# Modulation weights as four column groups of 256 columns, with the last two chunks placed in the second norm

## Chip, cores and metric

One Trainium2 chip, all eight NeuronCores of it. Each core runs the same program on its own 128 latent tokens and 32 context tokens, with the keys and values that these need; no core waits for another. The metric is device microseconds of the slowest core.

## What is computed

One layer of a diffusion backbone, in float32. The part that the change touches is the modulation: two conditioning vectors (`c` for the latent tokens, `c_ctx` for the context) go through one matrix of 1024 x 6144 and give a shift, a scale and a gate for each of two sub-layers.

```python
def _modulation(cond, w_mod, b_mod):
    m = jax.nn.silu(cond) @ w_mod + b_mod
    return jnp.split(m[:, None, :], N_MOD, axis=-1)
...
    shift1, scale1, gate1, shift2, scale2, gate2 = mod
    h = _rmsnorm(x, norm1_g) * (1 + scale1) + shift1
    u = h @ w_in
    q, k, v, p_in, c_in, g_in = _split_in(u)
...
    merged = gates[:, :, 0] * y_a + gates[:, :, 1] * y_b + gates[:, :, 2] * y_c
    x = x + gate1 * (merged @ w_out)
    h2 = _rmsnorm(x, norm2_g) * (1 + scale2) + shift2
    a, b = jnp.split(h2 @ w_gu, 2, axis=-1)
    x = x + gate2 * ((jax.nn.silu(a) * b) @ w_down)
```

`y_a` is neighbourhood attention with all context keys, `y_b` a pooling mixer, `y_c` a convolution mixer. `gate2`, columns 5120 to 6143 of the matrix, is needed only in the last residual.

## The kernel before

**The stream of weights.** All weights lie in HBM as a list of 172 units (`UNITS`) of 128 x 1024 floats, 512 KB each, in the order in which SyncE (SP) loads them. A ring `w_raw` of six slots takes them; from `U_LATE` on four slots `w_raw_late` join it, in the place of V, once the last product with V is done (`valued`). A load waits until the unit that had its slot before has been used (line 362).

**Two kinds of units.** Most units are split: ScalarE (ACT) rounds the unit to `w_hi` (line 785), VectorE (DVE) makes the rest `w_lo` (line 1039), both in rings of four, and TensorE (PE) multiplies `w_hi` with both halves of the rows and `w_lo` with the upper one. Modulation and branch ("mix") units are plain: PE reads them from their slot, and the slot is free when PE is done (`unit_done`).

**Modulation.** The matrix is cut into twelve chunks of 512 columns, a chunk into four units of two 128-row tiles (`mod_unit`, line 436). The stationary operand is `silu_c_stack`, 32 columns of which two are the conditioning vectors; the weights stream past it, 512 columns at a time, in plain float32, which the trace shows as two passes for a matmul. Tile k goes to column group k mod 4 of the array, so a unit has two groups, the next unit the other two, and each of the four groups adds up two tiles. Then ACT copies the 128 x 512 sums to `mod_rows` (line 801), PE turns them in four transposes (`mod_turn`, line 444), and DVE adds the four groups with one reduce and then the bias (`mod_sum`, lines 1050 and 1054).

**The order on PE.** Sums of squares for the first norm (line 453); chunks 0 and 1, which hold what the first four of eight k-tiles of the normed rows need; three V units together with chunks 2 and 3 between them (`kv_together`, line 467); chunk 4; then eight iterations of the loop over V and K units, each with its products, a chunk (5 to 10), the turn of the chunk before and the turn of V (lines 513 and 515). After that Q and the mixers' inputs (lines 529 and 544), a stage in which gate products, scores (line 559), softmax, transposes and the products of probabilities and values (line 608) interleave; the branch products (line 646); the output projection with the second norm's sums of squares (line 662); the up and the down products (lines 418 and 419). Chunk 11 lies in four pieces around the output projection: one unit ahead of it, one ahead of its last two sums of squares, two behind. The kernel then waits there for the second norm (root on ACT line 909, reciprocal on DVE line 1253, rows on DVE and GpSimd, halves on lines 1011 and 1369). Chunk 11 is turned ahead of the third pair of up units.

**What sets the order.** Nothing is scheduled: each engine runs its own list, as the code writes it, and the engines meet at semaphores. `unit_done` counts PE's units, and since PE doesn't make them in the order in which they are loaded, a table (`FIRST`) gives each one's place in PE's order.

Of the kernel before, what the change touches and what calls it, by code (L numbers as in the profile page):

```python
# [100 lines left out]
FIRST = {u: n for n, u in enumerate([unit for q in range(EARLY) for unit in chunk(q)] +  # L101
                                    [unit for n in range(2 * PAIRS) for unit in [KV[n]] + (chunk(EARLY + n) if EARLY + n < CHUNKS - 1 else [])])}
UNITS += [("q", i, 0) for i in range(PAIRS)]
UNITS += [("pool", 0, 0), ("pool", 1, 0), ("glu_gate", 0, 0), ("glu", 0, 0), ("glu_gate", 1, 0), ("glu", 1, 0)]
UNITS += [("gate", m, b) for m in range(KD) for b in range(3)]
UNITS += [("mix", m, 0) for m in range(KD)]
UNITS += [("mod", CHUNKS - 1, 0)] + [("out", m, 0) for m in range(KD)] + [("mod", CHUNKS - 1, r) for r in range(1, 4)]
# [5 lines left out]
assert sorted(AT[unit] for unit in FIRST) == list(range(len(FIRST)))  # L113
# [13 lines left out]
U_LATE = U_MIX - 3  # L127
RAW_SLOT = [u % RAW for u in range(NU)]
for _u in range(U_LATE, NU):
    _v = (_u - U_LATE) % (RAW + LATE)  # L130
    RAW_SLOT[_u] = (U_LATE + _v) % RAW if _v < RAW else _v
RAW_USE = [RAW_SLOT[:u].count(RAW_SLOT[u]) for u in range(NU)]
RAW_BEFORE = [max((w for w in range(u) if RAW_SLOT[w] == RAW_SLOT[u]), default=None) for u in range(NU)]

# [30 lines left out]
def build(nc, arrays):  # L165
# [4 lines left out]
    with ExitStack() as ctx:  # L170
# [34 lines left out]
        mod_rows = sb("mod_rows", [P, 512])  # L205
# [46 lines left out]
        yc = sb("conv_out", [P, 2, NO], F32, at + 4 * 2 * NO)  # L252
        hid = sb("hidden_hi_lo", [P, HT, 2 * NO], FR, at)
# [24 lines left out]
        const_in, x_in, raw_in = sem("const_in"), [sem(f"x_in{n}") for n in range(4)], [sem(f"raw_in{n}") for n in range(RAW + LATE)]  # L278
# [51 lines left out]
        def raw_of(u):  # L330
            n = RAW_SLOT[u]
            return raw[:, n, :] if n < RAW else late[:, n - RAW, :]

        def done(u):

            return unit_done, FIRST.get(UNITS[u], u) + 1
# [9 lines left out]
        def bank_of(kind, n):  # L346
            return {"kv": 2 * (n % 3), "mod": 6 + n % 2 if n < CHUNKS - 1 else 1, "own": 4 + n % 2, "out": 3 + n % 2, "down": 2 + n % 2}[kind]
# [3 lines left out]
        with nc.Block() as block:  # L351

            @block.sync
            def _(sp):
                def load(u):

                    before = RAW_BEFORE[u]
                    if before is not None:
                        sp.wait_ge(*(low_at(before) if is_split(before) else done(before)))
                    if u == U_LATE + RAW:  # L360
                        sp.wait_ge(valued, PAIRS)
                    sp.dma_start(raw_of(u), d["weights"][u]).then_inc(raw_in[RAW_SLOT[u]], 16)
# [45 lines left out]
            def _(pe):  # L408
# [12 lines left out]
                def mod_unit(q, r):  # L421
                    u = AT["mod", q, r]
                    pe.wait_ge(*raw_at(u))
                    if r == 0 and q >= 2:

                        pe.wait_ge(mod_read, q - 1)
                    if r == 0 and q == CHUNKS - 1:
# [105 lines left out]
                def mixer_unit(kind, t):  # L533
# [3 lines left out]
                    if kind == "pool":  # L537
                        pe.wait_ge(mod_read, CHUNKS - 1)
# [170 lines left out]
                for n in range(2 * PAIRS):  # L709
# [4 lines left out]
                    if EARLY + n < CHUNKS - 1:  # L714
                        for r in range(4):
                            mod_unit(EARLY + n, r)
                    if EARLY + n - 1 < CHUNKS - 1:
# [36 lines left out]
                mod_unit(CHUNKS - 1, 0)  # L754
# [22 lines left out]
            def _(act):  # L777
# [19 lines left out]
                def copy_mod(q):  # L797
# [3 lines left out]
                    nc.scalar.activation(mod_rows[:, :], ps[:, bank_of("mod", q), :], ACT.Copy).then_inc(mod_copied, 1)  # L801
# [136 lines left out]
                for n in range(2 * PAIRS):  # L938
# [10 lines left out]
                    if EARLY + n < CHUNKS - 1:  # L949
                        copy_mod(EARLY + n)  # L950
# [63 lines left out]
                copy_mod(CHUNKS - 1)  # L1014
                for j in range(HT):
# [5 lines left out]
                    if j:  # L1021
                        hidden_upper(j - 1)
                for v in range(HT):
# [10 lines left out]
            def _(dve):  # L1034
# [9 lines left out]
                def mod_sum(q):  # L1044
# [4 lines left out]
                    turned_ = ps[:, bank_of("mod", q), :].rearrange("p (t a n) -> p t n a", a=GROUPS, n=GROUP)[:, :, 0:2, :]  # L1049
                    nc.vector.tensor_reduce(m, turned_, AX, ALU.add).then_inc(mod_read, 1)  # L1050
# [242 lines left out]
                for n in range(2 * PAIRS):  # L1293
# [4 lines left out]
                    if EARLY + n - 1 < CHUNKS - 1:  # L1298
# [81 lines left out]
                for j in range(HT):  # L1380
# [10 lines left out]
                    if j == 3:  # L1391
                        mod_sum(CHUNKS - 1)
# [214 lines left out]
```

## Time and profile before

| what | value |
|---|---|
| median of 3 runs | 435.9 us (435.44 to 438.49) |
| the profiled execution | 436.74 us |
| its span on the slowest core, core 0 | 434.8 us |
| spans of the eight cores | 425.9 to 434.8 us |
| PE busy | 394.5 us, 91% |
| DVE busy | 295.0 us, 68% |
| ACT busy | 217.5 us, 50% |
| moved by DMA | 98.95 MB, 228 GB/s |

The time of an execution is that of the slowest core and holds about 2 us beside the span, which reaches from the first to the last instruction. All views below are of core 0 of that execution where no other core is named; times in them count from the start of the span. PE overlaps its weight loads (PEld) with matmuls.

### The profile page before, as it was taken

How to read it: one execution, taken by the hardware profiler on the slowest of the kernel's cores; microseconds unless marked ns; L12 is line 12 of the kernel's file. 1: busy time of each engine (PE TensorE's matmuls, PEld its weight loads, DVE VectorE, ACT ScalarE, POOL GpSimd, SP SyncE). 2: the span in 40 equal slices, each digit the busy share in tenths (PEclk: the TensorE clock that was granted, in tenths of full speed). 3: DMA queues.
4: the chain of work that ended last, by engine and by line, in shares of the span. 5: the costliest groups of instructions: out<-in, count | busy, mean ns of one | idle time of the engine just before them, and what ended most of it. 6: DMA issues, size and time to landing. Idle time of an engine off the chain costs nothing.

```text
span 434.8 us, 7419 instructions; the slowest of 8 cores (425.9 to 434.8 us)
## 1 busy us (share of the span) xinstructions
PE 394.5 (91%) x2852; PEld 360.0 (83%) x2852; DVE 295.0 (68%) x522; ACT 217.5 (50%) x387; POOL 128.1 (29%) x164
## 2 busy tenths in 40 slices
PE   0566999999999999898799998979999999999993
PEld 0214576688899999898799997969999999999992
DVE  0486551322247749898888489879989988867763
ACT  4416152322246553655566636576566665665530
POOL 0000023000020019999800002633654454422210
PEclk9995999999999999999999999989999999999998
DMA  7999789976967829654341899675887888868001
GB/s 182 332 266 308 232 317 295 301 275 229 289 246 230 266 75 319 197 172 164 125 151 44 245 344 340 233 284 203 264 285 264 264 265 253 250 220 304 5 2 60
DMA packets 32131, 98.95 MB, mean 228 GB/s; under 512 B 4576, under 2 KB 8800, under 8 KB 32096
## 3 DMA queue, kind: packets, MB, share of 16 engines
q1 hardware_dynamic: 30944, 96.64, 68.3%
q10 hardware_dynamic: 1152, 1.84, 1.3%
q8 instruction: 23, 0.38, 0.4%
q14 instruction: 12, 0.10, 0.1%
HBM read 97.68 MB, written 0.79 MB: 226 GB/s over the span
## 4 chain that ended last, share of the span: by engine, by line
PE 74%; DVE 12%; DMA 6%; ACT 4%; issue 2%; SPq 0%; DVEq 0%; ACTq 0%
PE ps L418 25%; PE ps L467 14%; PE ps L419 10%; PE ps L436 5%; PE ps L529 5%; DVE w_lo L1039 4%; DMA w_raw<-weights_dram 4%; PE ps L544 3%; PE ps L646 3%; DMA x<-xT_dram 2%; PE ps L530 2%; PE ps L545 2%; PE ps L453 2%; ACT w_hi L785 1%; PE ps L444 1%
## 5 line engine op out<-in xcount | busy, mean ns | idle before, releaser
L1039 DVE TENSOR_TENSOR w_lo<-w_raw,w_hi 128x1024 fp32r<-128x1024 f32 x85 | 105.6, 1249 | 29.1 <-ACT w_hi L785 28.8
L785 ACT ACTIVATE w_hi<-w_raw 128x1024 fp32r<-128x1024 f32 x85 | 88.1, 1054 | 31.8 <-PE ps L419 16.6
L418 PE MATMUL ps<-h_hi_lo,w_hi 128*128 128x320 f32 x352 | 92.4, 350 | 2.7 <-DVE h_hi_lo L1369 2.7
L419 PE MATMUL ps<-h_hi_lo,w_lo 128*128 128x160 f32 x352 | 83.6, 238 | 0.0
L418 PEld LDWEIGHTS ps<-h_hi_lo,w_hi 128*128 128x128 f32 x352 | 66.8, 190 | 3.8 <-issue 3.5
L419 PEld LDWEIGHTS ps<-h_hi_lo,w_lo 128*128 128x128 f32 x352 | 68.1, 193 | 0.0
L529 PE MATMUL ps<-x_mixers_hi_lo,w_hi 128*128 128x320 f32 x224 | 61.2, 353 | 0.0
L467 PE MATMUL ps<-x_hi_lo,w_hi 128*128 128x352 f32 x256 | 54.8, 337 | 3.0 <-DVE x_hi_lo L1066 3.0
L530 PE MATMUL ps<-x_mixers_hi_lo,w_lo 128*128 128x160 f32 x224 | 53.6, 239 | 0.0
L467 PEld LDWEIGHTS ps<-x_hi_lo,w_hi 128*128 128x128 f32 x256 | 43.9, 195 | 7.8 <-issue 7.0
L418 PE MATMUL ps<-hidden_hi_lo,w_hi 128*128 128x320 f32 x176 | 46.2, 348 | 0.0
L1039 DVE TENSOR_TENSOR w_lo<-w_raw_late,w_hi 128x1024 fp32r<-128x1024 f32 x31 | 38.5, 1241 | 9.4 <-ACT w_hi L785 9.1
L530 PEld LDWEIGHTS ps<-x_mixers_hi_lo,w_lo 128*128 128x128 f32 x224 | 43.7, 195 | 0.0
L529 PEld LDWEIGHTS ps<-x_mixers_hi_lo,w_hi 128*128 128x128 f32 x224 | 43.1, 192 | 0.2
L419 PE MATMUL ps<-hidden_hi_lo,w_lo 128*128 128x160 f32 x176 | 41.5, 236 | 0.0
L785 ACT ACTIVATE w_hi<-w_raw_late 128x1024 fp32r<-128x1024 f32 x31 | 32.3, 1054 | 14.3 <-PE ps L419 14.2
L436 PE MATMUL ps<-w_raw,silu_c_stack 128*32 128x512 f32 x192 | 30.6, 617 | 4.4 <-DMA w_raw<-weights_dram 4.4
L419 PEld LDWEIGHTS ps<-hidden_hi_lo,w_lo 128*128 128x128 f32 x176 | 33.6, 191 | 0.0
L418 PEld LDWEIGHTS ps<-hidden_hi_lo,w_hi 128*128 128x128 f32 x176 | 33.0, 187 | 0.0
L1489 POOL TENSOR_TENSOR up_rows<-up_rows 128x160 f32<-128x160 f32 x22 | 17.9, 813 | 49.7 <-DVE up_rows L1094 49.7
L467 PE MATMUL ps<-x_hi_lo,w_lo 128*128 128x352 f32 x128 | 31.9, 332 | 0.0
L1479 POOL TENSOR_SCALAR x_normed<-x_own,gain 128x128 f32<-128x128 f32 (+1 forms) x16 | 11.5, 727 | 56.1 <-DVE x_own L1244 56.1
(187 smaller groups left out, 674.7 us busy)
## 6 DMA issues: line engine op xcount, KB each, us to landing
w_raw<-weights_dram SPq DMA_DIRECT2D x137, 512.0 KB, 5.8
w_raw_late<-weights_dram SPq DMA_DIRECT2D x35, 512.0 KB, 5.1
x<-xT_dram SPq DMA_DIRECT2D x4, 832.0 KB, 11.1
bias<-rpb_dram ACTq DMA_DIRECT2D x8, 224.0 KB, 3.7
x_own<-xT_dram SPq DMA_DIRECT2D x1, 640.0 KB, 4.9
yT_dram<-x_normed SPq DMA_DIRECT2D x4, 160.0 KB, 2.1
past_k<-past_kT_dram SPq DMA_DIRECT2D x1, 512.0 KB, 9.2
v<-past_v_dram SPq DMA_DIRECT2D x2, 128.0 KB, 6.4
```

The lines of the kernel that those rows point to most:

```text
L418: mm(out[:, 0:2 * NO], wh, rows[:, 0:2 * NO], start=first, stop=False)
L419: return mm(out[:, 0:NO], wl, rows[:, 0:NO], start=False, stop=last)
L436: m = mm(ps[at:at + GROUP, bank_of("mod", q), :], stack[:, k, :], raw_of(u)[:, 512 * x:512 * (x + 1)], start=(k < GROUPS), stop=(k >= KD - ...
L467: m = mm(ps[:, bank + c, 0:HALF_T], w, X[:, a, k, EX + c * HALF_T:EX + (c + 1) * HALF_T], start=(k == 0 and part_ == 0), stop=(k == KD - 1 ...
L529: mm(out.rearrange("p (a n) -> p a n", a=2), wh, xm[:, k, :, 0:NO], start=(k == 0), stop=False)
L530: m = mm(out[:, 0:NO], wl, xm[:, k, 0, 0:NO], start=False, stop=(k == KD - 1))
L544: mm(out[:, 0:MT], wh, xm[:, k, a, :], start=(k == 0 and a == 0), stop=False)
L646: m = mm(ps[:, bank + b, 0:NO], raw_of(u)[:, tile(k)], rows[:, i, :], start=(i == 0), stop=(i == n - 1))
L785: nc.scalar.activation(hi[:, slot(u), :], raw_of(u), ACT.Copy).then_inc(hi_ready, 1)
L1039: nc.vector.tensor_tensor(lo[:, slot(u), :], raw_of(u), hi[:, slot(u), :].bitcast(F32), ALU.subtract).then_inc(lo_ready, 1)
L1479: m = nc.gpsimd.tensor_scalar(xn2[:, k, a:b], x1[:, k, a:b], gain[:, 1, k, j:j + 1], 0.0, ALU.mult, ALU.add)
L1489: nc.gpsimd.tensor_tensor(rows[:, 3, :], rows[:, 0, :], rows[:, 1, :], ALU.mult).then_inc(up_step, 1)
```

## The change

1. A modulation unit becomes four matmuls of 256 columns, one in each column group: tile x and half of the columns `half` go to group 2x + half. All four units of a chunk add into the same four groups. The sums take 128 x 256, so ACT copies 256 columns, PE turns them with two transposes, and DVE adds two groups for each half, with two reduces.
2. Chunk 10 leaves the loop over V and K, and chunk 11's first unit its place ahead of the output projection: the eight units of both chunks now lie in the second norm, two ahead of the last two sums of squares, six behind (`PAUSE`). They are turned ahead of the second and the fourth pair of up units.
3. The first six of them (`KEPT`) get slots of their own, `w_raw_kept`, in the space of K. SP loads them ahead of the branch units, after the last score (`scored`). The last two go through the rings. `RAW_SLOT` is counted without the six, and `MADE_AT` takes the place of `FIRST` for all units.

```diff
+K_CHUNKS = CHUNKS - 2
-    UNITS += [KV[_n]] + (chunk(EARLY + _n - 1) if EARLY + _n - 1 < CHUNKS - 1 else [])
+    UNITS += [KV[_n]] + (chunk(EARLY + _n - 1) if EARLY + _n - 1 < K_CHUNKS else [])
...
+PAUSE = chunk(CHUNKS - 2) + chunk(CHUNKS - 1)
+KEPT = 6
...
+UNITS += PAUSE[:KEPT]
 UNITS += [("mix", m, 0) for m in range(KD)]
-UNITS += [("mod", CHUNKS - 1, 0)] + [("out", m, 0) for m in range(KD)] + [("mod", CHUNKS - 1, r) for r in range(1, 4)]
+UNITS += [("out", m, 0) for m in range(KD)] + PAUSE[KEPT:]
...
-U_LATE = U_MIX - 3
+U_LATE = U_MIX - KEPT - 3
+HELD = {AT[unit]: n for n, unit in enumerate(PAUSE[:KEPT])}
...
-        mod_rows = sb("mod_rows", [P, 512])
+        mod_rows = sb("mod_rows", [P, 2 * P])
...
+        kept = sb("w_raw_kept", [P, KEPT, KD * P], F32, at + 4 * 4 * NO)
...
+                    if u in HELD:
+                        sp.wait_ge(scored, HEADS)
...
                     for x in range(2):
-                        k = 2 * r + x
-
-                        at = GROUP * (k % GROUPS)
-                        m = mm(ps[at:at + GROUP, bank_of("mod", q), :], stack[:, k, :], raw_of(u)[:, 512 * x:512 * (x + 1)],
-                               start=(k < GROUPS), stop=(k >= KD - GROUPS), tile_position=(0, at))
+                        for half in range(2):
+                            at = GROUP * (2 * x + half)
+                            w = slice(512 * x + 256 * half, 512 * x + 256 * (half + 1))
+                            m = mm(ps[at:at + GROUP, bank_of("mod", q), 0:2 * P], stack[:, 2 * r + x, :], raw_of(u)[:, w],
+                                   start=(r == 0), stop=(r == 3), tile_position=(0, at))
...
-                    for n in range(4):
+                    for n in range(2):
                         m = nc.tensor.transpose(ps[:, bank_of("mod", q), tile(n)], mod_rows[:, tile(n)], ident[:, :])
...
-                mod_unit(CHUNKS - 1, 0)
                 for m_ in range(KD):
                     out_unit(m_)
...
-                mod_unit(CHUNKS - 1, 1)
+                mod_unit(CHUNKS - 2, 0)
+                mod_unit(CHUNKS - 2, 1)
                 sum_own(KD - 2, x1_squared, x1_summed)
                 sum_own(KD - 1, x1_squared, x1_summed)
-                mod_unit(CHUNKS - 1, 2)
-                mod_unit(CHUNKS - 1, 3)
+                mod_unit(CHUNKS - 2, 2)
+                mod_unit(CHUNKS - 2, 3)
+                for r in range(4):
+                    mod_unit(CHUNKS - 1, r)
                 up_first()
                 for j in range(1, HT):
-                    if j == 2:
-                        mod_turn(CHUNKS - 1)
+                    if j in (1, 3):
+                        mod_turn(CHUNKS - 2 + j // 2)
...
-                    nc.scalar.activation(mod_rows[:, :], ps[:, bank_of("mod", q), :], ACT.Copy).then_inc(mod_copied, 1)
+                    nc.scalar.activation(mod_rows[:, :], ps[:, bank_of("mod", q), 0:2 * P], ACT.Copy).then_inc(mod_copied, 1)
...
-                    nc.vector.tensor_reduce(m, turned_, AX, ALU.add).then_inc(mod_read, 1)
+                    for half in range(2):
+                        done_ = nc.vector.tensor_reduce(mod[:, first + 2 * half:first + 2 * half + 2, :], turned_[:, half, :, 0:2, :], AX, ALU.add)
+                    done_.then_inc(mod_read, 1)
```

PE's list around the second norm, before: `x_squared` are the sums of squares, `merged_hi_lo` the output projection, `h_hi_lo` the up products.

```order
L419 MATMUL ps<-merged_hi_lo,w_lo 128x160
L662 MATMUL ps<-x_squared,ones 128x160
L436 MATMUL ps<-w_raw,silu_c_stack 32x512 x2
L662 MATMUL ps<-x_squared,ones 128x160 x2
L436 MATMUL ps<-w_raw,silu_c_stack 32x512 x4
L418 MATMUL ps<-h_hi_lo,w_hi 128x320
```

The same place in the changed kernel, whose lines count from its own file.

```order
L442 MATMUL ps<-merged_hi_lo,w_lo 128x160
L686 MATMUL ps<-x_squared,ones 128x160
L460 MATMUL ps<-w_raw_kept,silu_c_stack 32x256 x8
L686 MATMUL ps<-x_squared,ones 128x160 x2
L460 MATMUL ps<-w_raw_kept,silu_c_stack 32x256 x16
L460 MATMUL ps<-w_raw_late,silu_c_stack 32x256 x4
L460 MATMUL ps<-w_raw,silu_c_stack 32x256 x4
L441 MATMUL ps<-h_hi_lo,w_hi 128x320
```

One unit (two matmuls of 512 columns) ahead of the sums became two units (eight of 256), and two units behind them became six.

SP's list of loads from the middle of the gate units to the first late slots, before; `new_k` and `new_v` are written out, the 14 are gate and branch units.

```order
L362 DMA w_raw<-weights_dram 128x1024 x6
L398 DMA new_kT_dram<-new_k 128x4x32
L400 DMA new_vT_dram<-new_v 128x4x32
L362 DMA w_raw<-weights_dram 128x1024 x14
L362 DMA w_raw_late<-weights_dram 128x1024 x4
```

And in the changed kernel.

```order
L385 DMA w_raw<-weights_dram 128x1024 x6
L421 DMA new_kT_dram<-new_k 128x4x32
L423 DMA new_vT_dram<-new_v 128x4x32
L385 DMA w_raw<-weights_dram 128x1024 x11
L385 DMA w_raw_kept<-weights_dram 128x1024 x6
L385 DMA w_raw<-weights_dram 128x1024 x3
L385 DMA w_raw_late<-weights_dram 128x1024 x4
```

The six kept loads stand between the last gate units and the first three branch units.

## Rows read from the trace of the kernel before

**Rows 1.** Cores: span of each and its mean granted TensorE clock.

```profile
core 0: 434.8 us, clock 0.972
...
core 2: 425.9 us, clock 0.987
```

**Rows 2.** By stretch: busy us and instructions per engine, then clock, DMA share, GB/s.

```profile
38.90:45.10 6.20, 6.18 (x22) 5.39 (x26) 6.02 (x9) 3.83 (x7) 0.00 (x0) 0.50 0.96 287
45.10:84.10 39.00, 38.26 (x251) 25.79 (x244) 14.79 (x34) 11.04 (x23) 5.89 (x9) 1.00 0.89 283
84.10:132.50 48.40, 48.40 (x322) 43.40 (x323) 16.26 (x34) 13.78 (x27) 2.70 (x2) 1.00 0.78 263
132.50:243.00 110.50, 105.42 (x850) 103.61 (x849) 87.63 (x182) 66.01 (x137) 51.78 (x73) 0.98 0.54 171
...
287.00:427.00 140.00, 139.90 (x1074) 139.41 (x1074) 112.24 (x169) 85.04 (x131) 53.02 (x52) 0.99 0.66 219
...
287.00:289.00 2.00, 1.96 (x9) 1.79 (x9) 1.80 (x7) 1.52 (x6) 0.52 (x1) 0.60 0.98 377
```

**Rows 3.** Chain of waits in order, from 30 to 40: start us, us, what.

```profile
24.34 7.77 DMA w_raw<-weights_dram
...
32.16 1.95 PE ps L436 x4
...
34.12 0.60 ACT mod_rows L801
...
34.77 1.13 PE ps L444 x4
...
35.93 0.20 DVE mod L1050
```

**Rows 4.** Chain of waits in order, in the K/V stage.

```profile
74.87 8.09 DMA w_raw<-weights_dram
83.01 1.05 PE ps L436 x4
...
114.11 1.85 PE ps L436 x16
...
124.31 0.44 PE ps L444 x4
```

**Rows 5.** Timeline around the second norm, PE and ACT.

```profile
281.58 1.05 PE L436 MATMUL ps<-w_raw,silu_c_stack 128*32 128x512 f32 x4
...
283.31 1.07 PE L436 MATMUL ps<-w_raw,silu_c_stack 128*32 128x512 f32 x8
...
287.04 0.38 PE L418 MATMUL ps<-h_hi_lo,w_hi 128*128 128x320 f32 x1 [2.66 <-DVE h_hi_lo L1369]
...
292.15 0.58 ACT L801 ACTIVATE mod_rows<-ps 128x512 f32<-128x512 f32 x1
```

**Rows 6.** Weight loads of modulation: timeline rows, and all (ns min/median/max).

```profile
92.99 0.16 PEld L436 LDWEIGHTS ps<-w_raw,silu_c_stack 128*32 128x32 f32 x8 [0.22 <-issue]
93.44 0.13 PEld L436 LDWEIGHTS ps<-w_raw,silu_c_stack 128*32 128x32 f32 x4 [0.30 <-issue]
93.87 0.13 PEld L436 LDWEIGHTS ps<-w_raw,silu_c_stack 128*32 128x32 f32 x4 [0.30 <-issue]
...
L436 PEld LDWEIGHTS ps<-w_raw,silu_c_stack x192: 106/109/154, 22.9 to 283.4; 128*32 128x32 f32 x192
```

**Rows 7.** Chain of waits: products of probabilities and values, two column groups.

```profile
237.06 1.46 PE ps L608 x24
```

**Rows 8.** Gate and query products: core 0, then core 2 (first and last start).

```profile
L529 PE MATMUL ps<-x_mixers_hi_lo,w_hi x224: 308/347/549, 132.3 to 242.6; 128*128 128x320 f32 x112
...
L529 PE MATMUL ps<-x_mixers_hi_lo,w_hi x224: 308/347/417, 126.0 to 233.7; 128*128 128x320 f32 x112
```

**Rows 9.** Loads of SP in their timeline; scores on PE (ns, first and last start).

```profile
208.07 18.91 SPq L362 DMA_DIRECT2D w_raw<-weights_dram  x6
...
L559 PE MATMUL ps<-k_hi,q_lo x8: 365/365/546, 164.5 to 215.7; 128*128 128x448 f32 x8
```

More of the change, by code:

```diff
@@ L98 @@
 for _n in range(TOGETHER, 2 * PAIRS):
-    UNITS += [KV[_n]] + (chunk(EARLY + _n - 1) if EARLY + _n - 1 < CHUNKS - 1 else [])
-FIRST = {u: n for n, u in enumerate([unit for q in range(EARLY) for unit in chunk(q)] +
-                                    [unit for n in range(2 * PAIRS) for unit in [KV[n]] + (chunk(EARLY + n) if EARLY + n < CHUNKS - 1 else [])])}
+    UNITS += [KV[_n]] + (chunk(EARLY + _n - 1) if EARLY + _n - 1 < K_CHUNKS else [])
+MADE = [unit for q in range(EARLY) for unit in chunk(q)]
+for _n in range(2 * PAIRS):
+    MADE += [KV[_n]] + (chunk(EARLY + _n) if EARLY + _n < K_CHUNKS else [])
+PAUSE = chunk(CHUNKS - 2) + chunk(CHUNKS - 1)
+KEPT = 6
 UNITS += [("q", i, 0) for i in range(PAIRS)]
@@ L112 @@
 AT = {unit: u for u, unit in enumerate(UNITS)}
-assert sorted(AT[unit] for unit in FIRST) == list(range(len(FIRST)))
+MADE += [unit for unit in UNITS[len(MADE):] if unit[0] in ("mix", "out")] + PAUSE
+MADE += UNITS[len(MADE):]
+assert sorted(AT[unit] for unit in MADE) == list(range(NU))
+MADE_AT = {unit: n for n, unit in enumerate(MADE)}
 U_KV = AT["v", 0, 0]
@@ L123 @@
 AHEAD = RING - 1
-U_LATE = U_MIX - 3
[L128 to L131, printed above, removed]
+U_LATE = U_MIX - KEPT - 3
+HELD = {AT[unit]: n for n, unit in enumerate(PAUSE[:KEPT])}
+RAW_SLOT = []
+for _u in range(NU):
+    _v = sum(w not in HELD for w in range(_u))
+    if _u in HELD:
+        _s = RAW + LATE + HELD[_u]
+    elif _u < U_LATE:
+        _s = _v % RAW
+    else:
+        _s = (_v - U_LATE) % (RAW + LATE)
+        _s = (U_LATE + _s) % RAW if _s < RAW else _s
+    RAW_SLOT.append(_s)
 RAW_USE = [RAW_SLOT[:u].count(RAW_SLOT[u]) for u in range(NU)]
 RAW_BEFORE = [max((w for w in range(u) if RAW_SLOT[w] == RAW_SLOT[u]), default=None) for u in range(NU)]
+U_LATE_SLOT = RAW_SLOT.index(RAW)
 STEP_GATES = (3, 2, 2, 2, 2, 2, 2, 2, 3, 4)
@@ L277, in build @@
         sem = lambda name: ctx.enter_context(nc.semaphore(name))
-        const_in, x_in, raw_in = sem("const_in"), [sem(f"x_in{n}") for n in range(4)], [sem(f"raw_in{n}") for n in range(RAW + LATE)]
+        const_in, x_in, raw_in = sem("const_in"), [sem(f"x_in{n}") for n in range(4)], [sem(f"raw_in{n}") for n in range(RAW + LATE + KEPT)]
         mix_in, past_in, pv_in, bias_in, own_in = sem("mixer_consts_in"), sem("past_k_in"), sem("past_v_in"), [sem("bias_in0"), sem("bias_in1")], sem("x_own_in")
@@ L331, in raw_of @@
             n = RAW_SLOT[u]
-            return raw[:, n, :] if n < RAW else late[:, n - RAW, :]
+            return raw[:, n, :] if n < RAW else late[:, n - RAW, :] if n < RAW + LATE else kept[:, n - RAW - LATE, :]
         def done(u):
-            return unit_done, FIRST.get(UNITS[u], u) + 1
+            return unit_done, MADE_AT[UNITS[u]] + 1
         def low_at(u):
@@ L346, in bank_of @@
         def bank_of(kind, n):
-            return {"kv": 2 * (n % 3), "mod": 6 + n % 2 if n < CHUNKS - 1 else 1, "own": 4 + n % 2, "out": 3 + n % 2, "down": 2 + n % 2}[kind]
+            return {"kv": 2 * (n % 3), "mod": 6 + n % 2 if n < K_CHUNKS else 2 - n % 2, "own": 4 + n % 2, "out": 3 + n % 2, "down": 2 + n % 2}[kind]
         MIXER_BANK = {("pool", 0): 6, ("pool", 1): 7, ("glu_gate", 0): 0, ("glu", 0): 1, ("glu_gate", 1): 2, ("glu", 1): 3}
@@ L426, in mod_unit @@
                         pe.wait_ge(mod_read, q - 1)
-                    if r == 0 and q == CHUNKS - 1:
+                    if r == 0 and q >= K_CHUNKS:
                         pe.wait_ge(mix_read, KD - 1)
@@ L1013, in _ @@
                 load_table(5, ACT.Sigmoid)
-                copy_mod(CHUNKS - 1)
+                copy_mod(CHUNKS - 2)
                 for j in range(HT):
@@ L1022, in _ @@
                         hidden_upper(j - 1)
+                    if j == 1:
+                        copy_mod(CHUNKS - 1)
                 for v in range(HT):
```

20 lines of the change are left out of this document (11 added, 9 removed).

## The prediction

> **What bounds the kernel now.** I read the cores first: core 0 is the slowest, core 2 ends 8.9 us sooner with the same program [rows 1]. The table by stage shows why the modulation matters. From 45.1 to 84.1 TensorE is busy 38.26 of 39.0 us and from 84.1 to 132.5 all 48.4, so in the K/V stage each instruction taken from it is worth its length; from 132.5 to 243 DVE (87.63 of 110.5) and ACT share the path; from 287 to 427 it is TensorE again, 139.90 of 140.0 [rows 2]. From 38.9 to 45.1 it runs at the lower of its two levels, 1.2 GHz (0.50) [rows 2]. In the chain of waits three places belong to modulation units: at the start the last unit of chunk 1 lands at 32.11 and a unit of two matmuls, a copy, four transposes and a reduce follow one after another [rows 3]; at 83.01 the same with chunk 7, after a DMA of 8.09 us; and from 114.11 chunk 10 with its transposes [rows 4].
>
> **The change part by part.** The sum is made on the profiled execution, 436.74 us (span 434.8); the median of the runs shown is 435.9, 0.84 below it, so the forecast for the median is the sum taken from 435.9.
>
> *Column groups.* A unit has two tiles of 512 columns in two groups; it becomes four matmuls of 256 columns in four. A full chunk takes 1.85 us for 16 passes [rows 4], and a unit that comes alone 1.05 for its four [rows 5]: each group works by itself, so the chunk is four passes in each group, the lone unit two, and loads of later passes begin 0.43 us apart, the length of one [rows 6]. Halving the columns in twice the groups leaves a full chunk as it is and makes the lone unit half as long: at 83.01 it saves 0.43; at 32.16, at half clock, half of the streaming in 1.95 us, 0.85 [rows 3, 4].
>
> The price is twice as many passes, 32 for a chunk. From below: nothing, or a little less than nothing, if the loads hide as now, when eight weight loads take 0.16 us together and lie under a pass [rows 6]. From above: if each of the 32 loads stood alone with the 0.109 us that it lasts, 3.5 us for a chunk instead of 1.85 [rows 6]. The nearest row is the product of probabilities and values: 24 passes of 128 columns in two column groups in 1.46 us, 122 ns for a pass in its group [rows 7]; a pass of 512 columns takes 430, so 128 would be 107.5, and some 15 ns come on top. With four more passes in each group of a chunk that is 0.06 us, for the eight chunks 2 to 9 in the K/V stage 0.45. I take this, since it is the row that comes nearest in form, and keep 0 and 13.2 (8 times 1.65) as ends. The Trainium skill (TensorEngine Tiling (Array Packing), Instruction Overhead) says that a matmul carries some 60 cycles whatever its columns are. Paid one after another, 16 more of these are an estimated 0.4 us for a chunk by that page, 3.2 for eight, and the sum would be -2.8 instead of -5.5. By that rule, the trace agrees only in that a short pass costs something: 15 ns in its group, not 25 in a row.
>
> *Half the rows to turn.* Two transposes for four: one turn is 0.44 us [rows 4], so 0.22 less, and at the start, at half clock, some 0.45 of the 1.13 [rows 3]. ACT copies 256 columns, not 512: between 0 and half of its 0.60, I take 0.20; it matters at the start alone. DVE reduces twice: +0.17 there after the 0.20 of one [rows 3]; elsewhere it has idle time in the K/V stage.
>
> *Start:* -0.85 - 0.20 - 0.45 + 0.17 = -1.33. Units finish one by one rather than in pairs, so SP can reuse a slot up to 0.43 us sooner, both before chunk 1 and before chunk 7; the DMA queue is nearly full there, I take -0.2 each (0 to -0.4).
>
> *K/V stage:* turns 2, 3 and 4 save 0.66; turn 5 lies in the wait for chunk 7 and saves nothing; chunk 7 saves 0.43; turns 6 to 9 save 0.88. Chunk 10 goes away: 1.85, and its turn, 0.44 [rows 4]. What is late next: nothing on TensorE's side, which has weights ahead; four loads fewer stand in SP's queue before Q's weights. With -0.4 for the slots and +0.45 for the passes the stage and the start together give -1.33 - 0.40 - 0.66 - 0.43 - 0.88 - 2.29 + 0.45 = -5.54.
>
> *The stage from 132.5 to 243* starts earlier and keeps its length: on core 0 gate and query products run from 132.3 to 242.6, 110.3 us, on core 2, which arrives 6.3 us sooner, from 126.0 to 233.7, 107.7 [rows 8]. Into it come six loads of 0.5 MB, which wait for the last score and stand in SP's queue ahead of the first mixer weights. The last scores run at 215.7; SP's six loads there go out from 208.07 to 226.98, one for every 3 us [rows 9]. They go between the third and the fourth of these. The queue has room: 3 MB at 283 GB/s, as from 45.1 to 84.1 [rows 2], are 11 us; even after the last load of that run they would be over at 238, and the mixers start at 243. Cost 0; without that room, up to the 11 us of their transfer. The unit taken from ahead of the output projection costs nothing now either: what follows waits for DVE's merged rows.
>
> *The pause of the second norm.* Before, one unit stands ahead of the last two sums of squares (1.05 us from 281.58), two behind (1.07 from 283.31), and TensorE then waits 2.66 us for the normed rows, to 287.04 [rows 5]. Now two units stand ahead, in twice the groups: the same 1.05, at most 0.1 more. Six stand behind: six times 0.43 and 0.2 of filling, 2.8 us, over at 286.2, so 0.8 us before the rows are there. From above: at half clock 5.4 us, +1.6. From below: the clock, at 0.60 from 287 to 289 now [rows 2], may stay up, -0.3, because ACT's table load and the copy at 292.15 [rows 5] come before the next products anyway. The turn moves from unit pair 2 to 1 and 3, two halves for one whole. 0 in all, DVE's two more reduces hidden under TensorE's 140 us.
>
> **Sum:** 436.74 - 5.5 = 431.2; against the median, 435.9 - 5.5 = 430.4, and I write 430.3.
>
> **The rivals.** *The feed sets the pace.* If the loads land at 32.11 and 82.96 as before, whatever was saved up to then is lost in the wait for chunk 7; what is left is 0.43 + 0.88 + 2.29 - 0.1 = 3.5, 432.4. For it: in that stage 283 GB/s, the chain's 8.09 us of DMA. Against: these loads are issued when TensorE frees a slot, so they move with it [rows 4].
>
> *The middle stage gives it back.* DVE and ACT pace it; if something with a fixed date did (a bias load, the pooling chain), up to all would be lost, 435.9. Against: [rows 8], where the earlier core stays earlier.
>
> *The clock comes back sooner.* The 6.2 us at half clock from 38.9 [rows 2] cost 3.1; products that begin 1.5 us earlier and without a gap may get half of that, 428.7. For it: core 2, where the products begin earlier, has 0.987 overall, core 0 0.972 [rows 1]. Against: these rows show one return of the clock, and not what it came by.
>
> *Short passes cost more, in a row.* If the 15 ns of [rows 7] are paid by the four groups one after another, 16 more passes are 0.24 us for a chunk and 1.9 for eight instead of 0.45: -4.1, 431.8. For it: the product of [rows 7] has two groups, not four. Against: eight loads within 0.16 us [rows 6]. The Trainium skill's TensorEngine Tiling (Array Packing), Instruction Overhead, speaks for this case, and with its own figure puts it at an estimated 433.1.
>
> *Slower: the weight loads become the bound.* One mechanism: 32 loads of 32 columns queue up behind each other instead of under the passes. At the full 0.109 us each it costs 13.2 us in the K/V stage, 435.9 - 6.0 + 13.2 = 443.1; it decides from 0.75 us more for a chunk (6.0 over eight). For it: a load lasts half of what a pass of 256 columns will. Against: again the 0.16 us.
>
> **How the numbers follow.** Forecast 0.52 (its own range 428.6 to 432.0), feed 0.16, short passes 0.08, middle stage 0.07, clock 0.12, weight loads 0.05. A measurement of this kernel can tell about 1% from no change, that is 431.5 and 440.3. Faster by over 1%: 0.47 of the forecast's 0.52, the clock's 0.12 and 0.03 of the short passes', 0.62; slower 0.05; within, the rest, 0.33. The range reaches down past the clock's case, to 427.6, and up over the feed's, to 434.4; most of the middle stage's case and the slower one stay outside, a little over 1 in 10, and some of the lower edge.
>
> **What would show it right or wrong.** In the changed profile: a lone unit of 0.62 us at full clock; a full chunk of 1.75 to 1.95 (over 2.3 the loads have become the bound); turns of 0.22; K/V products beginning about 1.5 us sooner after chunk 1's landing and ending 5 to 6 us sooner; the kept loads issued between 212 and 221 with no gap at the mixers; the last modulation unit over before the first up product, with the wait for the normed rows still there. A K/V stage that is shorter by less than 3 us, a middle stage longer by 2, or up products that begin after a modulation unit would make it wrong.

## The result, and the profile after

The changed kernel takes 430.84 us in the median of four runs, the kernel before 436.77 beside it: a ratio of 0.987, 95% interval 0.983 to 0.992. Two later comparisons with the same kernel gave 0.990 (0.982 to 0.997) and 0.986 (0.983 to 0.989). The forecast was 430.3. In some executions the cores of a die ran at a lower clock and took longer; the medians and ratios here and below leave these out. The profiled execution took 428.89, against 436.74 before.

The cores of the changed kernel, its slowest and the one that was fastest before [rows 1]:

```profile
core 0: 427.1 us, clock 0.977
...
core 2: 424.1 us, clock 0.977
```

To see where 6 us went I cut every core's span at five instructions on TensorE: the first K/V product, the first query product, the first and the last branch product, and the first up product. From the first to the last branch product it is 17.29 us in all kernels. Means over the eight cores, us, one execution each (three of the changed kernel, two of the version with both edits):

| kernel | start | K/V stage | middle stage | last branch product to first up product | from there on |
|---|---|---|---|---|---|
| before | 36.89 | 92.28 | 109.13 | 26.86 | 148.21 |
| changed | 36.09 | 87.96 | 109.07 | 27.60 | 147.54 |
| groups alone | 36.42 | 90.48 | 110.05 | 26.86 | 148.28 |
| place alone | 37.10 | 89.99 | 109.84 | 27.68 | 148.19 |
| before, unit behind | 36.68 | 93.18 | 109.78 | 27.56 | 148.03 |
| none kept | 36.23 | 87.89 | 109.64 | 34.63 | 146.96 |
| four kept | 35.85 | 88.18 | 108.98 | 27.47 | 147.47 |
| unit ahead | 35.44 | 87.59 | 109.32 | 26.87 | 147.43 |
| unit twice | 36.38 | 88.26 | 109.76 | 26.86 | 147.59 |
| turn in the pause | 35.57 | 87.54 | 109.12 | 27.23 | 147.43 |
| both edits | 36.17 | 87.51 | 109.63 | 26.86 | 147.45 |

The start and the K/V stage give the gain; the output projection gives 0.74 us back, from the first up product on 0.67 are gained. Together that is 5.1 us on the mean of the cores; the time, which is that of the slowest core, fell by 5.9. The first two columns vary by 2 to 7 us from core to core, the fourth is the same to 0.05 us wherever the clock stays up, so it shows small effects that a whole time doesn't.

The chain of waits at the start, core 0, start us, us, what [rows 3]:

```profile
24.14 7.87 DMA w_raw<-weights_dram
...
32.05 1.12 PE ps L460 x8
...
33.20 0.39 ACT mod_rows L827
...
33.63 0.70 PE ps L468 x2
...
34.36 0.25 DVE mod L1079 x2
...
37.41 5.17 PE ps L491 x18
```

The unit went from 1.95 to 1.12 us, the copy from 0.60 to 0.39, the turn from 1.13 to 0.70, the sum from 0.20 to 0.25. The load lands 0.06 us sooner than before.

The chain in the K/V stage [rows 4]:

```profile
71.43 8.08 DMA w_raw<-weights_dram
...
79.55 0.64 PE ps L460 x8
80.19 0.37 PE ps L468 x2
...
88.97 1.86 PE ps L460 x32
...
101.47 0.37 PE ps L468 x2
...
109.60 0.22 PE ps L468 x2
```

A full chunk is 32 passes in 1.86 us, before 16 in 1.85; the lone unit of chunk 7 0.64, before 1.05; a turn 0.22 with nothing draining ahead of it, before 0.44. Chunk 10 is gone from here.

The stretches, columns as before [rows 2]:

```profile
37.40:42.60 5.20, 5.19 (x22) 4.97 (x26) 5.20 (x8) 3.67 (x7) 0.00 (x0) 0.57 1.02 350
42.60:78.90 36.30, 35.34 (x330) 26.99 (x330) 15.92 (x39) 10.43 (x25) 5.89 (x9) 1.00 0.94 297
78.90:124.90 46.00, 45.38 (x337) 42.62 (x334) 16.06 (x36) 12.65 (x26) 2.70 (x2) 1.00 0.75 241
124.90:234.50 109.60, 104.34 (x850) 102.19 (x848) 87.39 (x182) 65.84 (x137) 51.81 (x73) 1.00 0.63 205
252.00:256.90 4.90, 2.95 (x22) 2.57 (x20) 4.06 (x7) 3.77 (x5) 0.00 (x0) 1.00 0.98 345
256.90:260.20 3.30, 3.30 (x17) 3.30 (x15) 3.27 (x6) 1.79 (x5) 0.65 (x1) 0.50 1.04 339
...
279.50:427.00 147.50, 139.41 (x1076) 138.30 (x1076) 115.89 (x180) 85.70 (x134) 53.39 (x53) 0.99 0.64 212
```

The K/V products begin with 5.2 us at a mean clock of 0.57, where before 6.2 us ran at 0.50. And there is a new row: 256.90 to 260.20, TensorE fully busy at 0.50, that is at 1.2 GHz, the lower of its two levels. It is the start of the output projection, where before no core's clock fell. The timeline of TensorE there, core 0:

```profile
255.15 0.42 PE L441 MATMUL ps<-merged_hi_lo,w_hi 128*128 128x320 f32 x1 [1.30 <-DVE merged_hi_lo L1070]
...
256.29 0.42 PE L441 MATMUL ps<-merged_hi_lo,w_hi 128*128 128x320 f32 x1 [0.65 <-DVE w_lo L1067]
...
257.28 0.55 PE L441 MATMUL ps<-merged_hi_lo,w_hi 128*128 128x320 f32 x1
```

And core 3 of the same execution:

```profile
254.64 0.42 PE L441 MATMUL ps<-merged_hi_lo,w_hi 128*128 128x320 f32 x1 [1.31 <-DVE merged_hi_lo L1070]
...
255.78 0.41 PE L441 MATMUL ps<-merged_hi_lo,w_hi 128*128 128x320 f32 x1 [0.65 <-DVE w_lo L1067]
...
258.54 0.39 PE L441 MATMUL ps<-merged_hi_lo,w_hi 128*128 128x320 f32 x1 [0.48 <-DVE residual_rows L1124]
```

Both wait for the last merged rows and for split weights. On core 0 the products then take 0.55 us in place of 0.35 for 3.4 us, on core 3 they don't. Core 3's stretch there, columns as above:

```profile
256.60:260.00 3.40, 2.92 (x23) 2.76 (x22) 3.36 (x7) 2.07 (x4) 0.95 (x1) 1.00 0.99 325
```

Core 0 needs 27.78 us from the last branch product to the first up product, core 3 26.86. Five of eight cores fall here, one of them twice as long (29.28 us).

The timeline around the second norm's pause, TensorE of core 0 [rows 5]:

```profile
274.09 1.07 PE L460 MATMUL ps<-w_raw_kept,silu_c_stack 128*32 128x256 f32 x16
...
275.83 1.93 PE L460 MATMUL ps<-w_raw_kept,silu_c_stack 128*32 128x256 f32 x32
277.58 0.61 PE L460 MATMUL ps<-w_raw_late,silu_c_stack 128*32 128x256 f32 x8
278.02 0.61 PE L460 MATMUL ps<-w_raw,silu_c_stack 128*32 128x256 f32 x8
279.56 0.38 PE L441 MATMUL ps<-h_hi_lo,w_hi 128*128 128x320 f32 x1 [0.93 <-DVE h_hi_lo L1399]
...
285.09 0.44 PE L468 MATMUL ps<-ident,mod_rows 128*128 128x128 f32 x2 [0.46 <-ACT mod_rows L827]
```

The eight units fill most of the wait for the normed rows, 0.93 us of it is left of 2.66, and on seven of eight cores the clock now stays up here, where before it fell on all (0.60 from 287 to 289 on core 0 [rows 2]). Core 0 now, columns as above:

```profile
280.00:282.00 2.00, 1.83 (x12) 1.36 (x11) 1.83 (x8) 1.68 (x8) 0.03 (x1) 1.00 0.51 176
282.00:284.00 2.00, 2.00 (x17) 2.00 (x18) 1.80 (x8) 1.98 (x7) 0.00 (x0) 1.00 0.94 360
```

The kept loads go out where they were expected, in SP's timeline [rows 9]:

```profile
210.57 4.39 SPq L385 DMA_DIRECT2D w_raw_kept<-weights_dram  x6
```

### The profile page after: what moved, and what is told of

It is laid out like the page before. It is cut to its first block, busy times and chain, and to the rows that moved or that the text cites. A ratio compares the mean times of both kernels' runs of the same rounds, so it can differ in the third digit from the quotient of the medians.

```text
span 427.1 us, 7767 instructions; the slowest of 8 cores (423.1 to 427.1 us)
## 1 busy us (share of the span) xinstructions
PE 385.3 (90%) x3020; PEld 360.2 (84%) x3020; DVE 295.3 (69%) x534; ACT 215.0 (50%) x387; POOL 128.5 (30%) x164
## 4 chain that ended last, share of the span: by engine, by line
PE 71%; DVE 13%; DMA 8%; ACT 5%; issue 2%; SPq 0%; DVEq 0%; ACTq 0%
PE ps L441 25%; PE ps L491 13%; PE ps L442 10%; DMA w_raw<-weights_dram 5%; PE ps L553 4%; DVE w_lo L1067 4%; PE ps L460 3%; PE ps L568 3%; PE ps L670 3%; DMA x<-xT_dram 2%; PE ps L554 2%; PE ps L477 2%; PE ps L569 2%; ACT w_hi L811 2%; PE ps L686 1%
## 5 line engine op out<-in xcount | busy, mean ns | idle before, releaser
L1067 DVE TENSOR_TENSOR w_lo<-w_raw,w_hi 128x1024 fp32r<-128x1024 f32 x88 | 109.3, 1248 | 27.6 <-ACT w_hi L811 26.9
L811 ACT ACTIVATE w_hi<-w_raw 128x1024 fp32r<-128x1024 f32 x88 | 91.4, 1055 | 34.5 <-PE ps L442 20.4
L441 PE MATMUL ps<-h_hi_lo,w_hi 128*128 128x320 f32 x352 | 91.2, 346 | 1.1 <-DVE h_hi_lo L1399 0.9
L442 PEld LDWEIGHTS ps<-h_hi_lo,w_lo 128*128 128x128 f32 x352 | 67.1, 191 | 0.0
L553 PE MATMUL ps<-x_mixers_hi_lo,w_hi 128*128 128x320 f32 x224 | 59.9, 348 | 0.2 <-DVE gates L1124 0.2
L554 PEld LDWEIGHTS ps<-x_mixers_hi_lo,w_lo 128*128 128x128 f32 x224 | 42.8, 191 | 0.0
L553 PEld LDWEIGHTS ps<-x_mixers_hi_lo,w_hi 128*128 128x128 f32 x224 | 42.1, 188 | 0.6 <-issue 0.3
L1067 DVE TENSOR_TENSOR w_lo<-w_raw_late,w_hi 128x1024 fp32r<-128x1024 f32 x28 | 34.8, 1242 | 8.5 <-ACT w_hi L811 8.4
L811 ACT ACTIVATE w_hi<-w_raw_late 128x1024 fp32r<-128x1024 f32 x28 | 29.2, 1055 | 12.0 <-PE ps L442 12.0
L460 PE MATMUL ps<-w_raw,silu_c_stack 128*32 128x256 f32 x328 | 22.7, 396 | 6.0 <-DMA w_raw<-weights_dram 5.9
```

The lines of the kernel that those rows point to most:

```text
L441: mm(out[:, 0:2 * NO], wh, rows[:, 0:2 * NO], start=first, stop=False)
L442: return mm(out[:, 0:NO], wl, rows[:, 0:NO], start=False, stop=last)
L460: m = mm(ps[at:at + GROUP, bank_of("mod", q), 0:2 * P], stack[:, 2 * r + x, :], raw_of(u)[:, w], start=(r == 0), stop=(r == 3), tile_posit ...
L553: mm(out.rearrange("p (a n) -> p a n", a=2), wh, xm[:, k, :, 0:NO], start=(k == 0), stop=False)
L554: m = mm(out[:, 0:NO], wl, xm[:, k, 0, 0:NO], start=False, stop=(k == KD - 1))
L811: nc.scalar.activation(hi[:, slot(u), :], raw_of(u), ACT.Copy).then_inc(hi_ready, 1)
```

## The experiments

Theory A: the gain has two sources that add up, the column groups and chunk 10's place. Theory B: the unit that left the gap ahead of the output projection had held TensorE's clock there. Theory C: behind the pause the wait for copied rows and the turn are on the path.

**Groups alone.** The kernel before with these edits of the change only, and the copy and the sum that go with them:

```diff
                     for x in range(2):
...
+                        for half in range(2):
+                            at = GROUP * (2 * x + half)
...
-                    for n in range(4):
+                    for n in range(2):
                         m = nc.tensor.transpose(ps[:, bank_of("mod", q), tile(n)], mod_rows[:, tile(n)], ident[:, :])
```

> The kernel before with the four column groups alone (modulation units as four passes of 256 columns, rows of 256 columns, two transposes, two reductions); chunks 10 and 11 stay in their old places. Theory A (two independent sources: the column groups shorten the start, the lone units and the turns; chunk 10 leaves the K/V stage by itself): against the kernel before, the start -0.9 (the K/V products begin that much sooner), the K/V stage -2.9 (nine turns of -0.22 each and the lone units of chunk 7), the lone unit ahead of the output projection -0.4; together about -4.2 us, 432.6 us. Chunk 10 still costs 1.86 us in the K/V stage, the granted clock does not fall at the start of the output projection, and it still falls in the second norm's pause. Rival R1 (the gain of the change is the place of the two chunks, the groups only shift waits for weights): -1 us at most, 436. Rival R2 (short passes cost 15 ns each when the chunk is in a row): a chunk of 2.1 us instead of 1.86.

432.65 us in the median, ratio 0.989 (0.986 to 0.992). The K/V stage is 1.80 us shorter, the start 0.47 (-2.9 and -0.9 expected; one core's K/V stage is 94.53, with 4.2 us of waiting for weights). No core's clock falls at the output projection, all eight need 26.86 us; all eight fall in the pause. Chunk 10 costs what it cost, in the chain of waits:

```profile
108.38 1.86 PE ps L436 x32
...
118.37 0.22 PE ps L444 x2
```

R1 and R2 fall: the groups save something by themselves, and a chunk of 32 passes is no longer than one of 16.

**Place alone.** The changed kernel with the old unit, copy, turn and sum.

```diff
-                        for half in range(2):
-                            at = GROUP * (2 * x + half)
...
+                        at = GROUP * (k % GROUPS)
+                        m = mm(ps[at:at + GROUP, bank_of("mod", q), :], stack[:, k, :], raw_of(u)[:, 512 * x:512 * (x + 1)],
```

> The changed kernel with the old units (two passes of 512 columns, rows of 512 columns, four transposes, one reduction); chunks 10 and 11 in the second norm's pause, six units kept. Theory A: the K/V stage -2.3 us against the kernel before (1.85 of the chunk, 0.44 of its turn), the start as before, the output projection +0 to +1.0 (the granted clock falls at its start on some cores, as in the changed kernel), the pause and the first up products -0.3 to +0.5 (eight units of 0.53 to 1.05 us, of which 2.66 us of waiting hides a part): in all -1 to -2.5 us, about 434.5. Rival R1 (the place is the whole gain): -5 us, 431.5. Rival R3 (the K/V stage waits for weights that come no sooner, so a chunk less there buys nothing): 0, 436.5.

434.46 us, ratio 0.993 (0.990 to 0.996). K/V stage -2.29, against the -2.3 of chunk 10 and its turn, which is closer than cores that lie 2.6 us apart can carry; four of eight cores fall at the output projection (27.68 on the mean, +0.82). Its chunks there:

```profile
92.53 1.85 PE ps L460 x16
94.39 0.59 PE ps L468 x4
```

R1 and R3 fall. Start and K/V stage together are 2.3 us shorter by the groups alone and 2.1 by the place alone, 5.1 by both: two sources that add up, as far as a spread of some us between cores lets one say. Whole times don't settle it: -1.1% and -0.7%, against -1.3% for both, each known to between 0.3 and 0.5%. Place alone has the loss at the output projection in it, groups alone the falls in the pause.

**The kernel before, with its unit behind the output projection.**

```diff
-                mod_unit(CHUNKS - 1, 0)
                 for m_ in range(KD):
                     out_unit(m_)
...
+                mod_unit(CHUNKS - 1, 0)
                 mod_unit(CHUNKS - 1, 1)
```

Its load moves with it, behind those of the output projection.

> The kernel before with one edit: the modulation unit that stood between the branch products and the output projection comes behind the output projection, ahead of the other three (its load behind the loads of the output projection). Theory B (that unit filled a wait, and without it TensorE's granted clock falls there): on some cores the granted clock falls to half for 3.4 us or more at the start of the output projection, and from the last branch product to the first up product these take 27.8 us or more, the cores without a fall 26.8 as before. Rival (the fall in the changed kernel comes from something else that was changed, such as the kept loads that run beside the output projection): no core falls, all of them 26.8 or less.

Six of eight cores fall for 3.4 us and need 27.77 to 27.85 us, the two others 26.87. Core 0 by stretches, columns as above:

```profile
258.00:261.00 3.00, 1.69 (x11) 1.50 (x12) 2.71 (x4) 2.97 (x5) 0.00 (x0) 1.00 0.91 318
261.00:264.00 3.00, 3.00 (x16) 2.95 (x15) 2.96 (x5) 1.66 (x3) 0.93 (x1) 0.54 0.97 269
```

So neither the groups nor the kept loads are needed for the fall; taking that one unit away makes it.

**Unit ahead, and unit twice.** The first puts chunk 10's first unit back into the gap, the second computes it there and once more in the pause.

```diff
                     mix_unit(m_)
+                mod_unit(CHUNKS - 2, 0)
                 for m_ in range(KD):
                     out_unit(m_)
...
-                mod_unit(CHUNKS - 2, 0)
                 mod_unit(CHUNKS - 2, 1)
```

> The changed kernel with the first unit of chunk 10 back between the branch products and the output projection (four passes, 0.64 us; its load is one of the kept ones and is there in time). Theory B (the gap there lets TensorE's granted clock fall): no core falls there, all eight take 26.8 us from the last branch product to the first up product, and the time is 0.5 to 1.0 us below the changed kernel's. Weaker form: 0.64 us of passes, where the kernel before had 1.05, is too little, and some cores still fall: 0 to -0.5 us. Rival (the fall has another cause, the place of this unit doesn't matter): as many cores fall, the same time or +0.3.

> The changed kernel with chunk 10's first unit computed once more, ahead of the output projection, its result thrown away (overwritten in the pause, where all eight units still stand). It tells TensorE's activity from the order of the units. Theory B (what counts is that TensorE has work in that gap): no core's granted clock falls there, 26.9 us from the last branch product to the first up product on all eight. Rival (moving the unit out of the pause is what helped): about half of the cores fall as in the changed kernel, 27.8 us and more.

In both, all eight cores need 26.85 to 26.89 us and none falls. Unit twice, core 0:

```profile
252.14 0.64 PE L460 MATMUL ps<-w_raw_kept,silu_c_stack 128*32 128x256 f32 x8
...
255.29 0.42 PE L441 MATMUL ps<-merged_hi_lo,w_hi 128*128 128x320 f32 x1 [0.54 <-DVE merged_hi_lo L1072]
```

And the stretch behind it, columns as above:

```profile
256.90:260.20 3.30, 2.83 (x23) 2.67 (x22) 3.27 (x6) 1.96 (x5) 0.52 (x1) 1.00 0.93 300
```

The wait for merged rows is 0.54 us, not 1.30: the 0.64 us of passes lie in it and cost nothing. That the result is thrown away makes no difference, so it is TensorE's work in the gap that counts. The whole time of "unit ahead", 430.18 against 430.92 in the same comparison, agrees in sign, within its interval (0.986, 0.982 to 0.990).

**None kept, four kept.** The rest of the eight units comes through the ordinary slots.

```diff
-KEPT = 6
+KEPT = 0
```

and the same with 4.

> The changed kernel with no unit kept in K's place: all eight units of the pause come through the ordinary weight slots, loaded behind those of the output projection. Theory (the kept slots matter: what the pause reads must be there before the output projection ends, because each slot of the ring comes free only as a unit is read): TensorE waits for a DMA in the pause, chunks 10 and 11 end 2 to 6 us later and the up projection begins so much later, 433 to 437 us. Rival (the loads are early enough anyway, the weight queue has room there): the same as the changed kernel within 1 us, 430.8.

> The changed kernel with four kept units in place of six; the other four of the pause come through the ordinary slots. By the run with none kept (ScalarE waits for the up projection's weights behind the units that hold the slots, and the last squares of the norm stand behind that wait): four units in the ring where the kernel before had three, so one load more ahead of the up projection's first, +0 to +2 us from the last branch product to the first up product (27 to 30 us). Rival (each unit in the ring costs its share of the 7 us that the eight cost, 3.5 us for the four less the two that the changed kernel has, 1.7): 29.5 us on all cores.

Without kept units one execution took 439.72 us, and the stretch up to the first up product 34.63 on the mean, +7.0, more than expected. But TensorE doesn't wait for a DMA there. ScalarE's timeline on core 0, then TensorE's:

```profile
281.25 1.06 ACT L811 ACTIVATE w_hi<-w_raw_late 128x1024 fp32r<-128x1024 f32 x1 [5.66 <-DMA w_raw_late<-weights_dram]
282.21 0.55 ACT L931 ACTIVATE x_squared<-x_own 128x160 f32<-128x160 f32 x2
```

```profile
282.58 0.81 PE L686 MATMUL ps<-x_squared,ones 128*128 128x160 f32 x4 [4.21 <-ACT x_squared L931]
283.32 4.05 PE L460 MATMUL ps<-w_raw,silu_c_stack 128*32 128x256 f32 x40
```

The units hold slots until the pause, so a load of the up projection's weights comes late; ScalarE, in order, waits 5.66 us to split these, and the norm's last squares stand behind. With four kept it is 428.68 us in one execution and 27.47 on the mean, with the falls of the changed kernel (five cores) and nothing more: the lower end of what I expected, and the rival's 29.5 falls. A few units in the slots hide, as the three of the kernel before did; the cost begins somewhere between four in the slots and eight. That the slots are held until the pause is read from the code; the wait and what stands behind it are in the rows.

**Turn in the pause.** Chunk 10 is copied behind the norm's root and turned ahead of the first up products, chunk 11 takes its place behind the table load.

```diff
+                mod_turn(CHUNKS - 2)
                 up_first()
                 for j in range(1, HT):
-                    if j in (1, 3):
-                        mod_turn(CHUNKS - 2 + j // 2)
+                    if j == 2:
+                        mod_turn(CHUNKS - 1)
...
                 own_root(x1_summed, root2, 0)
+                copy_mod(CHUNKS - 2)
...
-                copy_mod(CHUNKS - 2)
+                copy_mod(CHUNKS - 1)
...
-                    if j == 1:
-                        copy_mod(CHUNKS - 1)
```

> The changed kernel with chunk 10's copy on ScalarE right behind the norm's root and its turn on TensorE ahead of the first up products; chunk 11's copy takes the place of chunk 10's, its turn comes ahead of the third pair of up products. Theory C (behind the pause TensorE's wait of 0.46 us for the copied rows at the first turn, and the turn itself, are on the path): -0.5 to -0.7 us against the changed kernel, no wait for copied rows left at a turn. Rival (the copy on ScalarE delays the biased rows that the first up products wait for): the wait of 0.93 us for these grows by 0.4 us, and the gain is 0 to -0.3.

The time is 430.32 us, against 430.92 in the same comparison; the ratios, 0.987 (0.982 to 0.991) and 0.990 (0.982 to 0.997), don't tell them apart. By the stages theory C falls. The wait at the turn is gone and the second pair of up products begins 0.80 us sooner (4.93 us behind the first up product in place of 5.73, core 4 of each), but the third no sooner (10.00 against 9.89). Core 4, TensorE, then ScalarE:

```profile
284.75 0.41 PE L441 MATMUL ps<-h_hi_lo,w_hi 128*128 128x320 f32 x1 [0.60 <-DVE w_lo L1067]
```

```profile
280.72 1.28 ACT L817 ACT_TABLE_LOAD   x1
...
282.13 0.37 ACT L828 ACTIVATE mod_rows<-ps 128x256 f32<-128x256 f32 x1
282.39 2.00 ACT L812 ACTIVATE w_hi<-w_raw 128x1024 fp32r<-128x1024 f32 x2
```

The next pair's weights are split on ScalarE only behind the table load and a copy, and DVE's half behind that: the wait moves there. On cores without a fall the time from the first up product on is 147.38 to 147.51 us, in three executions of the changed kernel 147.39 to 147.72: no gain that shows. The rival's small gain is what came, but not its mechanism: the wait for normed rows went down, from 0.9 us to 0.6, with the turn inside it. Whether the split ahead of the table load brings it was not tried.

**Both edits**, twice, beside the changed kernel each time.

> Both of the two edits before this one: chunk 10's first unit ahead of the output projection, and its turn in the pause. If both theories hold, their gains add: -1.0 to -1.7 us against the changed kernel, about 429.4 us. If the one gives the other's back (a pause with one unit fewer in which TensorE's clock falls again): -0.5 or less.

> The version with chunk 10's first unit ahead of the output projection and its turn in the pause, once more beside the changed kernel: by the stages seen so far 0.8 us less from the last branch product to the first up product (26.86 on every core) and 0.2 us less behind it, so 429.8 us and -0.9 against the changed kernel, if the slowest core is as the others; the rival is that the K/V stage's own spread of some us between executions drowns it: the same within 0.5.

> The changed kernel once more, unchanged, beside the three others of this call: 430.8 us, within 1; from the last branch product to the first up product 26.8 us on cores whose granted clock stays full, 27.8 or more where it falls to half there.

> The changed kernel, unchanged, as the measure of the version with both edits in this call: 430.8 us, within 1; the granted clock falls at the start of the output projection on about half of the cores.

No core falls at either place in any of the 16 spans: 26.86 us, and 147.45 behind. Ratios to the kernel before: 0.9851 (0.9819 to 0.9882) and 0.9845 (0.9812 to 0.9878), medians 430.04 and 429.57 against 430.92 and 430.82 of the changed kernel beside them. Over twelve runs of each in all, the means are 430.0 and 431.1, a difference of 1.1 with a standard error of 0.6: by whole times a likely gain; by the stages 0.74 us in the stretch to the first up product, which is the first edit's. The executions beside them also show what can stir the changed kernel's time. In the one at 435.01, core 1 waited from 33 us to the end of the K/V stage (us in total, times, longest)

```profile
PE ps L460 <- DMA w_raw<-weights_dram: 6.8, 6, 1.9
```

6.8 us for modulation weights, 5.4 of them in the K/V stage, where core 0 waited 1.3; its stage took 93.30 us.

## Why the prediction came out

*Start, -1.33.* Held: 37.41 after a landing at 32.05, against 38.92 after 32.11, is 1.45 less on core 0. The unit gave -0.83, the copy -0.21, the turn -0.43, each within 0.03; the second reduction +0.05, not +0.17. But the chain was that of core 0, which ran it at half clock, and on the mean of the cores and three executions the start is only 0.80 shorter. In the kernel before, 6.8 us lie between the last unit's start and the first K/V product on three cores, 5.4 to 6.1 on the five others, where that unit ran at full clock; in the changed one 5.3 to 6.0 on all eight (one execution of each).

*Slots, -0.4.* Not seen: chunk 1's landing moved by 0.06 us, and the last load of chunk 7 still takes 8.08 us in the chain and is waited for. On the mean of the cores TensorE waited 1.9 us for modulation weights in the K/V stage (three executions), before 0.6. So a part of the rival "feed" is there. Against it stands that the modulation products fell by 3.4 us there, not by the 2.3 that chunk 10 and the lone unit of chunk 7 make: other units that wait for their loads come alone too, and most likely a shorter unit then waits longer for the next. The two nearly cancel.

*Turns, lone unit, chunk 10.* -0.22, -0.41 and 1.85, as worked out; place alone measured -2.29 for -2.29, as said closer than its spread. The stage and the start together give -5.1 over three executions, -5.54 predicted; what is missing is missing at the start.

*Short passes, +0.45.* This term missed: nothing. 32 passes in 1.86 us and 16 in 1.85 leave some 2.5 ns for each of the four passes more in a group, not the 15 that I took from the product in two groups. I had divided its whole 1.46 us by its twelve passes. In the trace these follow one another every 109 ns in their group, 2 more than 107.5; the rest, some 0.15 us, stands once, at the start and the end of the row. A chunk has the same: 1.85 us for four passes of 430. The weight loads kept their 0.11 us and stayed under the passes:

```profile
L460 PEld LDWEIGHTS ps<-w_raw,silu_c_stack x328: 106/110/155, 23.0 to 278.0; 128*32 128x32 f32 x164
```

The Trainium skill's TensorEngine Tiling (Array Packing), Instruction Overhead, with its 60 cycles for a matmul, would have had an estimated 0.4 us more for a chunk. By that rule the trace doesn't agree: it has 0.01. The Trainium skill's TensorE: Matmul & The Clock Gate (Wait — 56ns, not 53.3ns?) puts the fixed part of a matmul at full clock at about 2.5 ns, and by that rule the trace agrees.

*The clock comes back sooner.* I gave it 0.12 as a rival. On core 0 a part of it is there: lost to the clock behind the first product are 0.43 of 5.2 us, 2.2, where it was half of 6.2, 3.1. On the mean of the cores it isn't: behind the first product the lower level lasts 4.9 us in three executions of the changed kernel, 4.0 in the one of the kernel before.

*The middle stage, 0.* Held: 109.13 and 109.07. The kept loads left within 4.4 us, and no mixer waited for them.

*The unit ahead of the output projection, "costs nothing now either".* This step failed. I saw that the unit lay in a wait for merged rows and concluded that without it only the wait would be longer. As work it is free, as the runs with it back show; but the longer gap let TensorE's clock fall on 31 of 56 cores in seven kernel executions without a unit there, and on none of 48 in the six with one (the run with none kept is left out, its stretch is another). A fall of 3.4 us costs 0.92 (27.78 to 26.86), one of 6.8 some 2.3 to 2.4. The Trainium skill (TensorE: Matmul & The Clock Gate, Terms) takes half of the time at half clock as the penalty, an estimated 1.7 for 3.4 us. The trace has less, 0.92. Of the difference 0.48 us is core 3's wait at 258.54, which core 0 doesn't have; the rest is open.

*The pause, 0.* -0.67, below the -0.3 that was its lower end: the clock stays up, as that bound had it, and was worth more. With three or four units there the clock fell on 24 of 24 cores, with seven or eight on 4 of 80. "Over at 286.2, 0.8 us before the rows are there" was 0.93 us.

So the total is near the forecast in part by luck, with missed terms against each other: the output projection's +0.74 and the pause's -0.67; the passes' 0.45 that was not paid and the slots' 0.4 that was not got; in the K/V stage longer waits and shorter products. The rivals "middle stage", "short passes in a row" and "weight loads become the bound" fell.

## What to carry to other kernels

An instruction that fills a wait can be free as work and still be worth its place: before it is moved, ask what the engine's clock does when the gap is empty. Here passes that were split over column groups cost next to nothing, 0.01 us for a chunk, with their weight loads under other passes; what got shorter is the latency of a unit that comes alone, and everything behind its rows. A row's whole time, divided by its passes, holds its start and end too: the price of one more pass is the step from pass to pass. Where weights wait in slots for a late reader, look at the engine that takes its work in order and needs the slot next: it, not the reader, will show the cost.

## What I had not expected of the hardware

Two waits of 1.3 and 0.65 us, with one pair of products between, were enough for the clock to fall on some cores and not on others of one execution, with the same program and the same waits to 0.01 us. Why one core falls and another doesn't stays open. 0.64 us of passes in the first of these stopped it on every core seen. The Trainium skill (TensorE: Matmul & The Clock Gate, Part 1) says it in one sentence, "the default state is throttled, and activity releases the throttle"; the two runs with work put back agree.
